# Two tiles share the last eight column groups of the first up product, and the first tile of x is loaded in four pieces

### What does this kernel compute?

```python
def swiglu(x, w_up, w_down):
    gate, up = jnp.split(x @ w_up, 2, axis=-1)
    return (jax.nn.silu(gate) * up) @ w_down

def reference(x, ...):                 # x: (8, 2048, 1024) float32, D_FF = 2816
    x = layer_norm(ALPHA * x + 0.5 * swiglu(x, ffn1_w_up, ffn1_w_down), ln1_g, ln1_b)
    mix = hybrid_mixer(x, ...)         # block-sparse attention and a short gated convolution,
                                       # 8 heads of 128; 3 past blocks of 256 keys and the own one
    x = layer_norm(ALPHA * x + mix, ln2_g, ln2_b)
    return layer_norm(ALPHA * x + 0.5 * swiglu(x, ffn2_w_up, ffn2_w_down), ln3_g, ln3_b)
```

### What does the change do?

The plan interleaves up groups 14 to 21 of tile 0 with the same groups of tile 1 on the same panels, so these eight panels are loaded once and not twice, and the eight groups leave the rows of tile 0's attention. Tile 1's hidden values of these groups are kept in the part of `VV` that tile 1's values fill later. The first x comes in four transfers of 512 KB, two issued by SyncE and two by ScalarE; GpSimd issues the first panel when the first of ScalarE's has landed, in two halves without a wait between them. The x of tile 1 comes in four pieces, behind panels 7, 8, 10 and 12.

```diff
-    return stage, unit[1], blocks[i] // 16, late
+    tile = 0 if unit[0] == "U" and shared(unit[1], unit[2], unit[3]) else unit[1]
+    return stage, tile, blocks[i] // 16, late
...
 def tanh_form(t, w, j):
 
-    return (t, w) not in ((0, 1), (3, 2)) and ((t, w) != (1, 1) or j >= 8)
+    return half_form(t, w) and ((t, w) != (1, 1) or 8 <= j < SHARED)
...
+def shared(t, w, j):
+
+    return (t, w) == (1, 1) and j >= SHARED
...
+        return [("U", tt, w, j, u) for j in range(j0, SHARED if (tt, w) == (1, 1) else NJ) for u in range(2)]
...
-    out = stage_ffn(0, 1)
+    out = []
+    for j in range(NJ):
+        out += [("U", t, 1, j, u) for t in range(2 if j >= SHARED else 1) for u in range(2)]
+    out += stage_ffn(0, 1)[2 * NJ:]
...
+X_PANEL = [("U1", 0, p, False) for p in (7, 8, 10, 12)]
...
+        def hid_at(t, w, j):
+
+            if shared(t, w, j):
+                i = j - SHARED
+                return VV[:, 4 + i // 2, 4 * (i % 2):4 * (i % 2) + 4, 0:128]
+            return hF[:, j, :]
+
+        def as_hid(t, w, j, x):
+            return x.rearrange("p (a b) -> p a b", b=128) if shared(t, w, j) else x
+
+        def up_buf(t, w, j):
+            return (j + 1) % 2 if shared(t, w, j) else j % 2
...
-                if gi == 0 and unit == ("U", 0, 1, 0, 0):
+                if gi == 0:
                     if i == 0:
-                        e.wait_ge(*at("slot0", 0, "front"))
+                        e.wait_ge(*(at("slot0", 0) if unit[4] == 0 else at("back0")))
...
-                if j == 0 and u == 0:
+                if (j == 0 or shared(t, w, j)) and u == 0:
                     if w == 1 and t == 0:
                         def first(k):
                             e.wait_ge(*at("xca" if k % 2 == 0 else "xcd", k))
+                    elif (t, w) == (1, 1):
+                        for q in range(4):
+                            e.wait_ge(*at("xbl1", q))
...
+                if n == 0 and (t, w) == (1, 1):
+                    for j in range(8 * part, SHARED):
+                        e.wait_ge(*at("hid", 1, 1, j))
+                elif n == 0:
                     e.wait_ge(*at("hid", t, w, 10 + 8 * part))
-                group(unit, b, lambda k: hF[:, 11 * part + k, :], first, part == 0, part == 1)
+                group(unit, b, lambda k: hid_at(t, w, 11 * part + k), first, part == 0, part == 1)
...
+            for q in (1, 3):
+                e.dma_start(out=xf[:, 2 * q * T:2 * (q + 1) * T].rearrange("p (c s) -> p c s", c=2),
+                            in_=xTv[:, 2 * q:2 * q + 2, 0:T]).then_inc(*landed("xq%d" % q))
...
+                    if half_form(t, w) and not tanh_form(t, w, j):
+                        e.scalar_tensor_tensor(out=hid_at(t, w, j), in0=as_hid(t, w, j, tb[i][:]), scalar=2.0,
+                                               in1=as_hid(t, w, j, pbk[bank_of["U", t, w, j, 1]][:, :]),
                                                op0=ALU.mult, op1=ALU.mult).then_inc(*sig("hid", t, w, j))
...
-            e.dma_start(out=ring[0][:, 0:1024], in_=first[:, 0:1024]).then_inc(*landed("slot0", 0, "front"))
-            e.wait_ge(*at("slot0", 0, "front"))
-            e.dma_start(out=ring[0][:, 1024:2048], in_=first[:, 1024:2048]).then_inc(*landed("slot0", 0))
+            e.wait_ge(*at("xq1"))
+            e.dma_start(out=ring[0][:, 0:1024], in_=first[:, 0:1024]).then_inc(*landed("slot0", 0))
+            e.dma_start(out=ring[0][:, 1024:2048], in_=first[:, 1024:2048]).then_inc(*landed("back0"))
...
-                if PANEL_FEED[gi] == ("U1", 0, 14, False):
-                    load_xb(1)
+                if PANEL_FEED[gi] in X_PANEL:
+                    q = X_PANEL.index(PANEL_FEED[gi])
+                    e.dma_start(out=xb[1][:, 2 * q:2 * q + 2, :], in_=xTv[:, 2 * q:2 * q + 2, T:2 * T]).then_inc(*landed("xbl1", q))
...
-            for c in range(8):
-                e.dma_start(out=xf[:, c * T:(c + 1) * T], in_=xTv[:, c, 0:T]).then_inc(*landed("xq%d" % c))
+            for q in (0, 2):
+                e.dma_start(out=xf[:, 2 * q * T:2 * (q + 1) * T].rearrange("p (c s) -> p c s", c=2),
+                            in_=xTv[:, 2 * q:2 * q + 2, 0:T]).then_inc(*landed("xq%d" % q))
```

More of the change, by code:

```diff
@@ L27 @@
 NSLOT = 7
+SHARED = 14
 NEG = -1.0e30
@@ L160, in pack_cst, with half_form @@
     return c
+def half_form(t, w):
+    return (t, w) not in ((0, 1), (3, 2))
 def tanh_form(t, w, j):
-    return (t, w) not in ((0, 1), (3, 2)) and ((t, w) != (1, 1) or j >= 8)
+    return half_form(t, w) and ((t, w) != (1, 1) or 8 <= j < SHARED)
+def shared(t, w, j):
+    return (t, w) == (1, 1) and j >= SHARED
 def bare(t, li):
@@ L267, in ups @@
     def ups(tt, w, j0=0):
-        return [("U", tt, w, j, u) for j in range(j0, NJ) for u in range(2)]
+        return [("U", tt, w, j, u) for j in range(j0, SHARED if (tt, w) == (1, 1) else NJ) for u in range(2)]
     def downs(tt, w, n0=0, n1=8):
@@ L425, in at @@
         return self.handle[name], self.known[(name,) + key]
-SIGNALS = ["mm", "silu", "gh", "hid", "resid", "sq", "acc", "lnd", "xc", "msq", "rstd", "xhat", "xbn", "xfn", "kt", "ks", "km", "qv",
+X_PANEL = [("U1", 0, p, False) for p in (7, 8, 10, 12)]
+SIGNALS = ["back0", "mm", "silu", "gh", "hid", "resid", "sq", "acc", "lnd", "xc", "msq", "rstd", "xhat", "xbn", "xfn", "kt", "ks", "km", "qv",
            "vva", "vvd", "gsel", "bmax", "negm", "bias", "expp", "psc", "ta", "td", "rec", "dv", "ao", "cvh", "halo_in", "ub",
            "halo_out", "tapa", "tap", "co", "sga", "gy", "mrg", "setup", "cons", "lntab", "xca", "xcd", "xfl", "vecl", "identl", "tril", "pastl"] + \
-          ["xbl%d" % t for t in range(1, NT)] + ["xq%d" % c for c in range(8)] + ["slot%d" % i for i in range(NSLOT)] + \
+          ["xbl%d" % t for t in range(1, NT)] + ["xq%d" % c for c in range(4)] + ["slot%d" % i for i in range(NSLOT)] + \
           ["spw%d" % c for c in range(8)] + ["rl%d" % c for c in range(8)] + ["st%d" % c for c in range(8)]
@@ L628, in first @@
                 def first(k):
-                    if n == 0 and part == 1 and k >= 8:
+                    if n == 0 and part == 1 and k >= 8 and (t, w) != (1, 1):
                         e.wait_ge(*at("hid", t, w, 11 + k))
-                if n == 0:
+                if n == 0 and (t, w) == (1, 1):
+                    for j in range(8 * part, SHARED):
+                        e.wait_ge(*at("hid", 1, 1, j))
+                elif n == 0:
                     e.wait_ge(*at("hid", t, w, 10 + 8 * part))
-                group(unit, b, lambda k: hF[:, 11 * part + k, :], first, part == 0, part == 1)
+                group(unit, b, lambda k: hid_at(t, w, 11 * part + k), first, part == 0, part == 1)
             def norm_sums(t, li):
@@ L831, in up_gate @@
             def up_gate(t, w, j):
-                i = j % 2
+                i = up_buf(t, w, j)
                 e.wait_ge(*at("mm", "U", t, w, j, 0))
@@ L943, in gate @@
                              bias=hb[:, 8 * u + c:8 * u + c + 1], scale=0.5).then_inc(*sig("sga", t, c, u))
+            for q in (1, 3):
+                e.dma_start(out=xf[:, 2 * q * T:2 * (q + 1) * T].rearrange("p (c s) -> p c s", c=2),
+                            in_=xTv[:, 2 * q:2 * q + 2, 0:T]).then_inc(*landed("xq%d" % q))
             for c in range(0, 8, 2):
-                e.wait_ge(*at("xq%d" % c))
+                e.wait_ge(*at("xq%d" % (c // 2)))
                 e.copy(out=xb[0][:, c, :], in_=xf[:, c * T:(c + 1) * T]).then_inc(*sig("xca", c))
@@ L997, in up @@
                     e.wait_ge(*(at("gh", t, w, j) if tanh_form(t, w, j) else at("silu", t, w, j)))
-                    if tanh_form(t, w, NJ - 1) and not tanh_form(t, w, j):
-                        e.scalar_tensor_tensor(out=hF[:, j, :], in0=tb[i][:], scalar=2.0, in1=pbk[bank_of["U", t, w, j, 1]][:, :],
+                    if half_form(t, w) and not tanh_form(t, w, j):
+                        e.scalar_tensor_tensor(out=hid_at(t, w, j), in0=as_hid(t, w, j, tb[i][:]), scalar=2.0,
+                                               in1=as_hid(t, w, j, pbk[bank_of["U", t, w, j, 1]][:, :]),
                                                op0=ALU.mult, op1=ALU.mult).then_inc(*sig("hid", t, w, j))
@@ L1027, in resid @@
                 else:
-                    key, coef = ("D", t, w, n, 1), (0.5 * C_FFN if tanh_form(t, w, NJ - 1) else C_FFN)
+                    key, coef = ("D", t, w, n, 1), (0.5 * C_FFN if half_form(t, w) else C_FFN)
                     e.wait_ge(*at("mm", *key))
-                    e.wait_ge(*((at("xfl", t) if t > 0 else at("xq%d" % n)) if w == 1 else at("xfn", t, 1, n)))
+                    e.wait_ge(*((at("xfl", t) if t > 0 else at("xq%d" % (n // 2))) if w == 1 else at("xfn", t, 1, n)))
                 e.scalar_tensor_tensor(out=x, in0=pbk[bank_of[key]][:, :], scalar=coef, in1=old, op0=ALU.mult,
@@ L1289, in load_xb @@
             def load_xb(t):
-                if t >= 2:
-                    e.wait_ge(*at("mm", "U", t - 2, 2, NJ - 1, 1))
```

(7 more changed lines are left out.)

### What does the profiler show before the change?

The page is one execution under the profiler, slowest core; times in us unless marked ns, Lnnn a source line. Parts: engine busy times, 40 slices in busy tenths (PEclk is TensorE's granted clock), DMA queues, the critical chain, the costliest instruction groups (busy, mean ns, idle before and its releaser), DMA issues.

```text
span 1825.0 us, 30917 instructions; the slowest of 8 cores (1815.5 to 1825.0 us)
## 1 busy us (share of the span) xinstructions
PE 1755.5 (96%) x9712; PEld 878.1 (48%) x9712; DVE 1057.5 (58%) x1977; ACT 731.6 (40%) x1571; POOL 238.7 (13%) x456
## 2 busy tenths in 40 slices
PE   6999999999999999999999998999999999999996
PEld 2444544444644444444555544554454555554442
DVE  1135456556555676555667676765566776547345
ACT  1114333344432332252544454435246655543332
POOL 2111111111111111111111101111110110011110
PEclk9999999999999999999999999999999999999998
DMA  9999998999789899999877966978995565459994
GB/s 161 172 168 160 194 166 139 162 190 168 129 137 152 133 167 190 157 190 174 131 130 131 151 112 124 184 137 172 179 153 93 93 106 93 81 111 187 173 177 92
DMA packets 85596, 270.08 MB, mean 148 GB/s; under 512 B 9408, under 2 KB 12480, under 8 KB 85440
## 3 DMA queue, kind: packets, MB, share of 16 engines
q0 software_dynamic: 67056, 234.45, 78.5%
q1 hardware_dynamic: 18384, 33.64, 5.8%
HBM read 485.70 MB, written 16.78 MB: 275 GB/s over the span
## 4 chain that ended last, share of the span: by engine, by line
PE 86%; DMA 5%; DVE 4%; issue 2%; ACT 2%; DVEq 0%; ACTq 0%; POOLq 0%; SPq 0%
PE pb L589 38%; PE scr L589 35%; DMA ring<-wpk 4%; PE pb L720 3%; PE scr L702 2%; PE scr L668 2%; PE pb L747 2%; PE pb L668 1%; PE pb L742 1%; PE scr L641 1%; DMA KT<-spill 1%; PE scr L704 1%; DVE bm L1142 1%; ACT P L897 0%; DVE tb L993 0%
## 5 line engine op out<-in xcount | busy, mean ns | idle before, releaser
L589 PE MATMUL pb<-xb,ring 128*128 128x512 bf16 x2528 | 589.6, 381 | 10.6 <-DMA ring<-wpk 3.8
L589 PE MATMUL scr<-xb,ring 128*128 128x512 bf16 x2144 | 496.5, 383 | 24.9 <-POOL kmT L1301 13.8
L1287 POOL DMA_DIRECT2D ring<-wpk x440 | 232.8, 530 | 1530.2 <-PE pb L589 555.3
L589 PEld LDWEIGHTS pb<-xb,ring 128*128 128x128 bf16 x2528 | 240.9, 98 | 282.2 <-issue 19.4
L589 PEld LDWEIGHTS scr<-xb,ring 128*128 128x128 bf16 x2144 | 207.8, 99 | 272.1 <-issue 40.4
L589 PE MATMUL pb<-hF,ring 128*128 128x512 bf16 x804 | 181.5, 379 | 0.0
L589 PE MATMUL scr<-hF,ring 128*128 128x512 bf16 x796 | 179.1, 379 | 0.9 <-DVE hF L1230 0.9
L847 ACT ACTIVATE tb<-xf 128x512 f32<-128x512 f32 x80 | 50.4, 630 | 235.9 <-DVE xf L1031 201.9
L589 PEld LDWEIGHTS scr<-hF,ring 128*128 128x128 bf16 x796 | 76.7, 98 | 89.4 <-issue 2.8
L589 PEld LDWEIGHTS pb<-hF,ring 128*128 128x128 bf16 x804 | 76.9, 98 | 86.5
L894 ACT ACTIVATE P<-scr,bias 128x256 bf16<-128x256 f32 (+1 forms) x240 | 89.4, 481 | 60.8 <-DVE bias L1164 54.9
(11 more groups left out here) (146 smaller groups left out, 1838.7 us busy)
## 6 DMA issues: line engine op xcount, KB each, us to landing
ring<-wpk POOLq DMA_DIRECT2D x440, 512.0 KB, 9.7
spill<-xf SPq DMA_DIRECT2D x32, 256.0 KB, 10.2
xf<-xT SPq DMA_DIRECT2D x3, 2048.0 KB, 28.7
hF<-spill SPq DMA_DIRECT2D x24, 256.0 KB, 9.7
outT<-xf SPq DMA_DIRECT2D x24, 256.0 KB, 9.8
xb<-xT POOLq DMA_DIRECT2D x3, 1024.0 KB, 14.0
xf<-xT SPq DMA_DIRECT2D x8, 256.0 KB, 8.4
KT<-spill SPq DMA_DIRECT2D x8, 256.0 KB, 8.9
```

Source lines behind the costliest of these rows:

```text
L589: ins = e.matmul(pbk[b][:, :], lhsT=w[:, c0:c0 + 128], rhs=rhs(i), start=(opens and i == 0), stop=(closes and i == last), skip_group_check ...
L1287: e.dma_start(out=ring[slot][:], in_=src).then_inc(*landed("slot%d" % slot, gi))
```

### What were the times without the change?

| what | value |
|---|---|
| median of 3 runs | 1824.03 us (1823.46 to 1825.83) |
| the profiled execution: time, span of its slowest core | 1826.5 us, 1825.0 us |
| TensorE busy | 1755.5 us (96%) |
| VectorE, ScalarE busy | 1057.5 us (58%), 731.6 us (40%) |
| mean granted TensorE clock | 0.992 |
| DMA share, 22.3 to 71 us; 300 to 355 us | 1.05; 0.83 |
| TensorE busy in 0 to 215 us; 215 to 355 us | 197.70 us; 138.13 us |

### Faster or slower?

The kernel now needs 1.6% more time.

The changed kernel takes 1856.14 us (median of five executions), against 1825.83 us for the kernel before in the same runs: a ratio of 1.0164, 95% interval 1.015 to 1.0177. It is slower by about 30 us. Two of the five executions on either side ran slow, in the changed kernel with one die at a lower clock; they count in these two medians, and slow executions are left out of every ratio here.

What follows compares the result with a forecast made beforehand. TensorE was taken to bound the kernel, 1755.5 of 1825.0 us busy. 1824.0 - 2.5 - 3 + 4 = 1822.5 us, or 1820.5 with half the row waits hidden; forecast 1821.5 us, range 1814 to 1830 us.

Steps and rivals of the forecast that it cites:

- the price of the short rows: Attention rows of tile 0, after losing 128 of 592 filling matmuls: eight single-unit rows late by some 0.5 us each, +4 us.
- The start: Kernel start: first matmul still near 14 us, without the 1.25 us break and second slow stretch of 8 matmuls, -2.5 us.
- The wait for a weight panel: TensorE's idle 2.29 us at 73 us and slow matmuls after it, 4.0 us together, go; 1 us new waiting, -3 us.
- strongest way to the other side: Later attention rows paced by VectorE's chain, 20 late by 0.6 us, 12 us; tile 1's x stalls as before: 1832 us.

### Why was the prediction wrong?

The measured time, 1856 us, lies far above the predicted 1821.5 us and above the range of 1814 to 1830 us. **The main cause: the 128 matmuls that the sharing takes from the attention rows of tile 0 were what covered the rows' softmax chain (maximum, exponential and scaling, between a row's scores and its turn). The stretch of these rows took 152.2 us before and takes 153.8 us after, although 27.6 us of matmuls have left it.** Waits for a row's scaling and slow matmuls behind them took their place. With the same matmuls moved out of the rows and nothing shared, the kernel lost the same (1.0158 of before, against 1.0164). With 128 idle matmuls put back into the rows of the changed kernel its waits for the scaled row fell from 20.7 to 1.5 us, and the whole took the same time as without them, within the intervals.

- *The step that failed: the price of the short rows.* The forecast saw the mechanism, rows with a single unit too short for the chain on VectorE, and put it at "eight such rows late by some 0.5 us each, +4 us". The term was too small by a factor of seven: the rows lost 29.2 us. There were 11 waits of 0.3 to 3.4 us, 20.7 us together (1.9 us before), and 10.3 us of slow matmuls behind them. It took the 0.53 us by which one long row of before was late as the size of the wait. That row had 19 matmuls, 4.4 us, ahead of its turn; a short row, by the forecast's own figure, has 2.3 to 2.9 us. Against a chain of about 5.4 us from scores to turn, which the same row showed, the shortfall is 2.5 to 3.1 us, for eight rows 20 to 25 us. In the changed kernel the seven rows with the longest waits, 1.8 to 3.4 us, reached their turn 2.5 to 3.1 us after their scores, and it began 4.3 to 6.2 us after them. The number needed was the chain's length less the new row, not the old lateness.
- *The clock behind the waits.* The forecast charged slow matmuls at the start and at the panel wait, and none to the rows. Behind a row's wait of 2.92 us, 11 matmuls took 4.22 us instead of 2.54 us, at a granted clock of 0.58. The Trainium skill, "TensorE: Matmul & The Clock Gate" (What's actually happening), says that the throttled clock is the default and activity releases it; in this trace five of the seven longest waits, 2.01 to 2.92 us, have slow matmuls behind them, which agrees. Behind the longest wait, 3.36 us, and behind one of 1.80 us the granted clock stayed at 1.00.
- *The start, forecast -2.5 us, brought no gain where it was expected.* The forecast had a first matmul still near 14 us and no break behind it. The last casts of x end at 12.9 instead of 15.8 us, but the first panel, issued at 9.59 instead of 1.55 us, lets the first matmul begin at 16.30 instead of 13.75 us. The wait of 1.25 us for the panel's second half and the slow stretch behind it are gone, and the first 32 matmuls end at 26.00 us against 25.88 us (on the eight cores 22.6 to 27.0 us against 22.3 to 25.9 us). With the start changed alone the kernel took 0.9993 of before, interval 0.9982 to 1.0005, in which a gain of 2.5 us still lies. The Trainium skill, "DMA: Bandwidth & Descriptors" (Issuing engines are not separate DMA queues), says that transfers issued by several engines share the same 16 DMA engines and save only issue time; the trace agrees as far as it goes: issuing x falls from 7.69 us to about 1 us, and x lands earlier only while the panel, held back, lands later.
- *The wait for a weight panel, forecast -3 us, cost about 2.4 us more.* One wait of 2.29 us at 73 us became three of 1.13, 0.76 and 2.27 us, with slow matmuls behind the last again (16 in 5.30 instead of 3.62 us). The first scores of tile 0 come 30.1 us later, of which 27.6 us is work that was moved and 0.1 us the start. The forecast had x of tile 1 wanted "some 3 us earlier"; in the traces its first use moves from 137.04 to 77.36 us, and its load from one transfer issued at 47.80 us to four issued from 23.60 to 40.88 us. The three waits fall on the panels right behind the second, third and fourth of these pieces. The two kernels that kept x of tile 1 as one transfer behind panel 14, with only the start changed and with only the matmuls moved, have one wait at most on each core, 0.42 to 2.95 us long. So the waits come with the sharing and its loads; that the pieces of x cause them was not tested by itself.
- *What came back later:* at the norm sums of tile 1 the kernel is 31.7 us behind, at the end of the span 27.4 us. Waits for panels after that point fell from 6.1 to 2.7 us in the two traces; whether this is all was not followed.
- *The forecast's strongest way to the other side* named the right chain, but at 20 rows late by 0.6 us, 12 us, and 1832 us (with the start's -2.5 us and nothing gained at the panel its terms add up to 1833.5 us). The forecast's own lengths of chain and row would have given most of the loss.

### What carries over to other kernels?

Matmuls that fill the gaps of a latency-bound stage are not work to be saved there: before taking them away, compare the length of the chain they cover with what will stand between its first and last matmul, row by row and not on the mean. A share of TensorE near 100% in such a stage can mean that filling and chain are just in balance: here it was 150.33 of 152.2 us before the change, and 27.6 us of matmuls less did not shorten the stretch. If filling must go, move the use of the chain's result behind what is left: with the same work, a later turn, and the row's scaling ahead of the results of its filling matmuls on VectorE and ScalarE, about 20 of the 30 us came back.

### What did the runs show of the hardware that was not expected?

In the changed kernel the length of a single wait did not tell whether the clock fell. Behind a wait of 2.01 us the granted clock was 0.54; behind the longest, 3.36 us, it stayed at 1.00, and 11 matmuls took 2.53 us. The stretch behind that wait (time, busy time and counts of TensorE, weight loads, VectorE, ScalarE and GpSimd, then the granted clock):

```profile
337.40:339.80 2.40, 2.40 (x13) 1.10 (x12) 1.60 (x5) 0.67 (x2) 0.00 (x0) 1.00 0.00 0
```

At the very start, from 13.70 to 22.30 us, the records show a granted clock of 1.00 while the first 8 matmuls of the kernel before took 3.57 us, 446 ns each, twice the steady 216 to 221 ns. In that first stretch the pace of the matmuls, not the record, tells the speed.
